# Last addition of a dilated-window attention: denominators and numerators in one tensor each, numerators a batch later

**Profiler page.** The page is one execution under the profiler, slowest core; times in us unless marked ns, Lnnn a source line. Parts: engine busy times, 40 slices in busy tenths (PEclk is TensorE's granted clock), DMA queues, the critical chain, the costliest instruction groups (busy, mean ns, idle before and its releaser), DMA issues.

```text
span 931.0 us, 15584 instructions; the slowest of 8 cores (929.3 to 931.0 us)
## 1 busy us (share of the span) xinstructions
PE 895.5 (96%) x5814; PEld 501.5 (54%) x5904; DVE 464.9 (50%) x670; ACT 371.3 (40%) x546; POOL 74.1 (8%) x86
## 2 busy tenths in 40 slices
PE   4999999999999999999999999999999999999995
PEld 2786765558585876455544444444444444444442
DVE  3233446645465544754575455544833333333686
ACT  0103348752556235856652222222322222222575
POOL 5000000000000000000000000000000000000266
PEclk9999999999999999999999999999999999999998
DMA  9996112111200212111222122112195222200384
GB/s 127 159 162 97 24 24 35 24 24 24 47 13 1 47 24 35 24 23 24 47 43 48 26 43 46 26 38 40 24 200 156 37 38 40 40 1 1 104 282 181
DMA packets 21674, 55.83 MB, mean 60 GB/s; under 512 B 1760, under 2 KB 9952, under 8 KB 21216
## 3 DMA queue, kind: packets, MB, share of 16 engines
q0 software_dynamic: 16560, 36.97, 25.1%
q1 hardware_dynamic: 4752, 17.33, 5.4%
q10 hardware_dynamic: 288, 0.52, 0.1%
HBM read 83.39 MB, written 8.39 MB: 99 GB/s over the span
## 4 chain that ended last, share of the span: by engine, by line
PE 92%; ACT 2%; issue 2%; DMA 1%; DVE 1%; POOL 0%; DVEq 0%; ACTq 0%; POOLq 0%
PE pp L434 85%; PE pp L661 4%; PE pp L633 3%; DMA xO<-xo 1%; ACT PT L639 1%; ACT Uacc L690 1%; DVE ys L854 0%; ACT rz L692 0%; DVE PT L648 0%; DVE ob L892 0%; ACT junk L871 0%; ACT KT L499 0%; DVE Uacc L680 0%; DVE sd L861 0%; DVE ob L912 0%
## 5 line engine op out<-in xcount | busy, mean ns | idle before, releaser
L434 PE MATMUL pp<-xO,wr 128*128 128x512 bf16 x2363 | 530.3, 379 | 5.5 <-issue 2.2
L434 PEld LDWEIGHTS pp<-xO,wr 128*128 128x128 bf16 x2432 | 234.9, 98 | 280.2 <-issue 3.2
L639 ACT ACTIVATE PT<-pp 128x1024 bf16<-128x1024 f32 x96 | 93.1, 1021 | 96.1 <-PE pp L633 96.0
L434 PE MATMUL pp<-wr,xO 128*128 128x256 bf16 x768 | 89.1, 277 | 13.9 <-DMA xO<-xo 12.8
L479 DVE CAST V<-pp 128x512 bf16<-128x512 f32 (+1 forms) x74 | 48.4, 655 | 90.2 <-PE pp L434 90.1
L434 PEld LDWEIGHTS pp<-wr,xO 128*128 128x128 bf16 x768 | 81.3, 120 | 20.8 <-issue 15.0
L345 POOL DMA_DIRECT2D wr<-ws x54 | 28.8, 534 | 754.5 <-PE pp L434 596.3
L682 DVE TENSOR_TENSOR Uacc<-Uacc,pp 128x512 f32<-128x512 f32 x64 | 53.4, 871 | 66.4 <-PE pp L661 62.8
L827 DVE TENSOR_TENSOR mS<-pp,gcS 128x512 f32<-128x512 f32 x32 | 22.1, 692 | 116.8 <-PE pp L434 116.8
L648 DVE TENSOR_TENSOR PT<-PT,mk_bf 128x1024 bf16<-128x1024 bf16 x96 | 65.3, 691 | 24.5 <-ACT PT L639 22.1
L499 ACT ACTIVATE KT<-pp 128x512 bf16<-128x512 f32 x72 | 40.9, 582 | 76.9 <-PE pp L434 76.8
(11 more groups left out here) (58 smaller groups left out, 660.7 us busy)
## 6 DMA issues: line engine op xcount, KB each, us to landing
wr<-ws POOLq DMA_DIRECT2D x42, 512.0 KB, 6.0
xt<-xtok SPq DMA_DIRECT2D x16, 512.0 KB, 6.9
out<-ob SPq DMA_DIRECT2D x15, 512.0 KB, 3.0
xH<-xh POOLq DMA_DIRECT2D x4, 1024.0 KB, 57.4
wr<-ws POOLq DMA_DIRECT2D x8, 384.0 KB, 5.9
xO<-xo POOLq DMA_DIRECT2D x4, 512.0 KB, 17.1
xO<-xo POOLq DMA_DIRECT2D x2, 1024.0 KB, 33.5
wo<-wo POOLq DMA_DIRECT2D x2, 1024.0 KB, 20.7
```

The lines of the kernel that those rows point to most:

```text
L434: inst = e.matmul(ps[bank][:, c0:c0 + n], lhs[k], rhs[k], start=(k == 0), stop=(k == len(lhs) - 1))
L639: S.add("act", lambda e: e.activation(out=PT[h][:, :], in_=pp[h][:, :], func=AF.Exp), writes=[("PT", h)], banks=[2 * h, 2 * h + 1])
```

**Timings so far.**

| What | Value |
|---|---|
| Time, median of 3 runs | 931.93 us (931.74 to 932.11) |
| Profiled execution, its own time | 932.53 us |
| Its span, slowest core | 931.0 us |
| TensorE busy | 895.5 us (96%) |
| VectorE busy | 464.9 us (50%) |
| ScalarE busy | 371.3 us (40%) |
| Logarithms, 64x512 (L690) | 32 of 629 ns |
| Inverses, 64x512 (L692) | 32 of 629 ns |
| Additions into Uacc, 128x512 (L682) | 64 of 871 ns |
| Product of inverse and gate, 128x512 (L698) | 16 of 689 ns |
| Products with U, 64x512 (L702) | 32 of 686 ns |

**Task.**

```python
proj = x @ w_in      # q | k | v | g_att | h | b | c | g_conv | gate logits
# three head groups, (window, dilation) = (128, 1), (512, 4), (2048, 16); 8 heads of 64 each
for each group: out_g = softmax(q k^T / 8 within the window) v ; lse_g = log-sum-exp of the scores
mix   = softmax over the three groups of lse_g
y_att  = ((sum_g mix_g * out_g) * silu(g_att)) @ w_att_out
y_conv = ((b * causal_conv3(c * h)) * silu(g_conv)) @ w_conv_out
merged = sigmoid(gate_c) * y_conv + sigmoid(gate_a) * y_att
return layer_norm(2 ** 0.25 * x + merged @ w_o)
```

**Change tried.** In the third step of a pair, VectorE no longer adds a whole bank into Uacc. It adds z of each head into one half of rz, right after that head's product with V, and U of each head into one half of a new tensor Uf, after the masks of the next batch. One logarithm, one inverse, one product with the gate and one product with U then serve both heads. The first two come after the first fill job of that next batch, the products in the middle of its fill.

```diff
+        Uf = at("Uf", take(2048), [128, 512], F32)
...
-            def invert(m):
...
-                for (z, ro, h) in zs:
-                    S.add("act", lambda e, z=z: e.activation(out=z, in_=z, func=AF.Ln),
-                          reads=[("Uacc", h, m)], writes=[("Uacc", h, m)])
-                    S.add("act", lambda e, z=z, ro=ro: e.activation(out=ro, in_=z, func=AF.Exp, scale=-1.0),
-                          reads=[("Uacc", h, m)], writes=[("rz", h)])
+            ROWS = (slice(0, 64), slice(64, 128))
+
+            def zadd(m, h, ub):
+
+                us, zs, sl = ROWS[h], ROWS[1 - h], slice(512 * m, 512 * (m + 1))
+                S.add("dve", lambda e: e.tensor_tensor(out=rz[us, :], in0=Uacc[zs, h, sl], in1=ps[ub][zs, :], op=ALU.add),
+                      reads=[("Uacc", h, m)], writes=[("rz", h)], banks=[ub])
+
+            def uadd(m, h, ub):
+                us, sl = ROWS[h], slice(512 * m, 512 * (m + 1))
+                S.add("dve", lambda e: e.tensor_tensor(out=Uf[us, :], in0=Uacc[us, h, sl], in1=ps[ub][us, :], op=ALU.add),
+                      reads=[("Uacc", h, m)], writes=[("Uf", h)], banks=[ub])
+
+            rzs = [("rz", 0), ("rz", 1)]
+
+            def invert():
+                S.add("act", lambda e: e.activation(out=rz[:, :], in_=rz[:, :], func=AF.Ln), reads=rzs, writes=rzs)
+                S.add("act", lambda e: e.activation(out=rz[:, :], in_=rz[:, :], func=AF.Exp, scale=-1.0), reads=rzs, writes=rzs)
...
-                      reads=[("rz", 0), ("rz", 1), ("gatt", m)], writes=[("rz", 0), ("rz", 1)])
-                for h in range(2):
-                    hs = slice(64 * h, 64 * h + 64)
-                    S.add("dve", lambda e, h=h, hs=hs: e.tensor_tensor(out=aT[hp][hs, sl], in0=Uacc[hs, h, sl], in1=rz[hs, :], op=ALU.mult),
-                          reads=[("Uacc", h, m), ("rz", h)], writes=[("aT", hp, h, m)])
+                      reads=rzs + [("gatt", m)], writes=rzs)
+                S.add("dve", lambda e: e.tensor_tensor(out=aT[hp][:, sl], in0=Uf[:, :], in1=rz[:, :], op=ALU.mult),
+                      reads=rzs + [("Uf", 0), ("Uf", 1)], writes=[("aT", hp, h, m) for h in range(2)])
...
-                mid = 0 if ui == 0 and jj == 0 else (len(chunks[jj]) + 1) // 2
-                for fn in chunks[jj][:mid]:
+                now, deferred[:] = list(deferred), []
+                for add, _, _ in now:
+                    add()
+                mid = (len(chunks[jj]) + 1) // 2
+                for i, fn in enumerate(chunks[jj]):
+                    if i == mid:
+                        for _, _, div in now:
+                            div()
                     fn()
-                late = ui == 2 and jj == 3 and s < 11
-                now, deferred[:] = list(deferred), []
-                if not late:
-                    for inv, _ in now:
-                        inv()
-                for fn in chunks[jj][mid:]:
-                    fn()
-                if late:
-                    for inv, _ in now:
-                        inv()
+                    if i == 0:
+                        for _, inv, _ in now:
+                            inv()
+                ubs = [pv(jj, 0)]
                 if ui != 2:
-                    for _, div in now:
-                        div()
-                for h in range(2):
-                    uevac(jj, h, pv(jj, h))
-                if ui == 2:
-                    for _, div in now:
-                        div()
-                if ui == 2:
-                    deferred.append((lambda jj=jj: invert(jj), lambda jj=jj: divide(jj)))
+                    uevac(jj, 0, ubs[0])
+                else:
+                    zadd(jj, 0, ubs[0])
+                ubs.append(pv(jj, 1))
+                if ui != 2:
+                    uevac(jj, 1, ubs[1])
+                else:
+                    zadd(jj, 1, ubs[1])
+                    deferred.append((lambda jj=jj, ubs=ubs: [uadd(jj, h, ubs[h]) for h in range(2)], invert, lambda jj=jj: divide(jj)))
```

More of the change, by code:

```diff
@@ L683, in uevac @@
                           reads=allu, writes=allu if d > 1 else [("Uacc", h, m)], banks=[ub])
-            def invert(m):
-                sl = slice(512 * m, 512 * (m + 1))
-                zs = ((Uacc[64:128, 0, sl], rz[0:64, :], 0), (Uacc[0:64, 1, sl], rz[64:128, :], 1))
-                for (z, ro, h) in zs:
-                    S.add("act", lambda e, z=z: e.activation(out=z, in_=z, func=AF.Ln),
-                          reads=[("Uacc", h, m)], writes=[("Uacc", h, m)])
-                    S.add("act", lambda e, z=z, ro=ro: e.activation(out=ro, in_=z, func=AF.Exp, scale=-1.0),
-                          reads=[("Uacc", h, m)], writes=[("rz", h)])
+            ROWS = (slice(0, 64), slice(64, 128))
[11 more added lines that the diff above has]
+                S.add("act", lambda e: e.activation(out=rz[:, :], in_=rz[:, :], func=AF.Exp, scale=-1.0), reads=rzs, writes=rzs)
             def divide(m):
```

**Outcome.** Run time stayed within half a per cent, up by 0.28%.

The changed kernel took 934.86 us (median of 9 runs) against 932.05 us for the kernel before on the same chips: a ratio of 1.0028, 95% interval 1.0018 to 1.0038. It is slower by 0.28%, about 2.6 us; the ratio is that of the fast runs, while each median also counts one slow run.

What follows compares the result with a forecast made beforehand. The prediction took TensorE, busy through 96% of the span, to bound the attention. From 931.9 us it took 3.0 us of gain and added 3.8 us of loss: about 932.7 us, range 929.0 to 936.0.

Steps and rivals of the forecast that it cites:

- The gain: Attention, before the product with V: two full-height ScalarE operations for four, one eviction ahead; about 3 us of 3.8 us.
- TensorE's named waits, 3.8 us: Largest reach of the change: 3.3 us before the product with V in two places, 0.5 us on the masked probabilities.
- The 0.5 us on the masked probabilities: TensorE's attention waits on the masked probabilities, 0.5 us, counted in what the change can reach at most.
- The loss: U held in PSUM until the next batch's masks are done, four banks rotating: 1.0, 1.6 and 1.2 us, 3.8 us lost.
- The batch that begins with the halo projection: One batch starting with a 0.55 us halo projection; U's bank is wanted about 1.2 us early.
- The four batches with two projections: They would wait before both products with V, some 0.4 us each, 1.6 us.
- The ten other batches: Batches with three or more projections; the third needs U's bank, losing some 0.1 us each, 1.0 us.
- the first projection's start: Put at 450.93; two projections, 3.5 us, find free banks, so TensorE wants U's bank at 454.4.
- the forecast's batch: Batch used for timing: second mask ends at 453.61, U's addition needs some 0.7 us more, to 454.3.
- VectorE's extra 0.7 us in a batch: Four half-height additions for two full ones and one product fewer; 0.7 us more, showing only in the tightest batches.
- the three outcomes: Whole kernel: faster by over 0.2%, chance 0.24; within 0.2%, 0.46; slower by over 0.2%, 0.30.

**Why the prediction was right about the place and wrong about the sum.**

**The cause of the loss.** The change leaves U in its PSUM bank until VectorE has done both masks of the next batch, with only four banks in rotation for projections and products with V. TensorE, which is busy nearly all the time, runs into those banks. This delay costs 6.7 us: with the additions of U put back right behind those of z, and all else of the change kept, the stretch of attention from the first scores to those of the last batch fell from 390.85 to 384.34 us, the last batch got back 0.17 us, and the kernel took 928.73 us, 0.46% less than the kernel before where the change as made takes 0.28% more.

**The gain was mis-sized: 3.0 us forecast, 4.2 us there to be had.** The forecast took TensorE's named waits, 3.8 us, as the bound and some of it as gained. It is right that ScalarE's four half-height operations held up the evictions behind them. Without any wait on U, the batches behind the two tight steps (first and third pair of heads, two or three projections to a batch) fell from 8.54 to 6.73 us each, and the last batch of each of these steps from 5.31 to 5.01 us: 3.6 us and 0.6 us. The bound was too low: the view of waits named 3.3 us of this, and the other 0.9 us show only in the lengths of the batches. The 0.5 us on the masked probabilities, which the bound included, stayed.

With the additions of U at once, splitting the two full-height operations back into four at the same place cost 5.1 us (933.83 against 928.73 us) and left nothing of the gain: that kernel took as long as the kernel before within the noise, a ratio of 1.0007. So moving the work behind the first eviction is not enough without merging it. Whether merging is enough without the move is not shown. A third difference was not separated either: the kernel before took its logarithms in place in Uacc, and VectorE's additions into Uacc waited 3.6 us for them, in four places.

A logarithm over 64 partitions took 629 ns and one over 128 took 626 ns. The Trainium skill, page "ScalarE: Activation LUTs", section "Rules for kernel authors", budgets about 0.3 us for an activation whose bias is read through a pointer and 0.83 ns for each element, an estimate of 0.72 us for 512 elements in each partition. The activations here are given no bias; the trace has 0.63 us for both heights, less than the budget, and the same for half as many partitions.

**The loss was mis-sized: 3.8 us forecast, 6.7 us measured.** This is the term that failed, and most of the miss lies in one of its three parts. Each loss is measured against the kernel with the additions of U at once.

- The batch that begins with the halo projection was forecast to lose 1.2 us and lost 1.5 us, the largest single loss: the third projection stood 1.34 us for the addition of U, and the addition stood behind the second mask. Moving only the halo projection behind two full ones took 1.0 us of it away, with VectorE's work unchanged.
- The four batches with two projections were forecast to lose 0.4 us each, 1.6 us, and lost 0.42 to 0.45 us, 1.75 us. This part was right.
- The ten other batches, with three or more projections, were forecast to lose 0.1 us each, 1.0 us, because the addition of U would end just about when TensorE wants the bank. They lost 3.4 us. This is the step that failed.

Six of the ten, in the second and the last pair of heads, lost 0.16 to 0.39 us each, 1.25 us in all. The forecast took the first projection's start from a matmul row at 450.93 that holds 31 of the 32 matmuls. The trace of the kernel before has the weight loads of all 32:

```profile
450.70 6.59 PEld L434 LDWEIGHTS pp<-xO,wr 128*128 128x128 bf16 x32 [0.16 <-issue]
```

So the projection began at about 450.7, and by the forecast's own reckoning TensorE wants the bank at 454.2 instead of 454.4, ahead of the addition's end at 454.3. In the halo batch TensorE went on at 463.26, about 0.13 us after the first addition's end, and that comes on top.

The other four, the three-projection batches in the tight steps and right behind them, lost 0.45 to 0.81 us each, 2.2 us in all. There the product with U of the batch before and the two z additions stand ahead of the masks on VectorE, almost without a gap. In the kernel after:

```profile
158.02 0.62 PE L634 MATMUL pp<-QT,KT 64*128 64x128 bf16 x12
158.16 0.69 DVE L710 TENSOR_TENSOR aT<-Uf,rz 128x512 bf16<-128x512 f32 x1
158.57 3.63 PE L435 MATMUL pp<-xO,wr 128*128 128x512 bf16 x16
...
159.02 1.40 DVE L691 TENSOR_TENSOR rz<-Uacc,pp 64x512 f32<-64x512 f32 x2 [0.17 <-DVE aT L710]
160.46 1.29 DVE L649 TENSOR_TENSOR PT<-PT,mk_bf 128x1024 bf16<-128x1024 bf16 x2
...
161.66 1.39 DVE L696 TENSOR_TENSOR Uf<-Uacc,pp 64x512 f32<-64x512 f32 x2
...
162.48 1.89 PE L435 MATMUL pp<-xO,wr 128*128 128x512 bf16 x8 [0.29 <-DVE Uf L696]
```

The second mask ends 3.73 us after the batch's first scores, at 161.75, where the forecast's batch, one with four projections, has 3.45 us, from its first scores at 450.16 to 453.61. The addition of U comes that much later, and TensorE's third projection waits for it. The forecast said that VectorE's extra 0.7 us in a batch would show in the tightest batches, and gave it no time of its own.

**VectorE's load is not the cause by itself.** The kernel with the additions at once does as many half-height additions, of 685 ns each, and TensorE has no wait on them. In the tight steps of the kernel as changed it added to the loss, because it puts the masks later, and with them the read of the bank that is held.

**The outcome.** Gain and loss were forecast to cancel within 0.8 us, 932.7 us; they came to 4.2 less 6.7, +2.5 us in attention, and the whole kernel to about +2.6 us. The mechanism, the bank and the worst batch were foreseen; the sizes were not. Gain and loss were both forecast too low, by 1.2 and 2.9 us, so part of the error cancelled, and that is luck. Of the three outcomes the likeliest, within 0.2%, was missed: +0.28%, interval 0.18 to 0.38%, is the one that was given 0.30.

**What to carry to other kernels.**

Adding up two half-height operations into one full-height one is worth its time where other work queues behind them: at the same place in the queue two full-height operations in place of four saved 5.1 us here. Putting off the read of a PSUM bank is not free when that bank is in a short rotation: count how long the free banks last at the pace of the fullest engine, for the shortest jobs that can come first, and compare it with the end of the whole queue ahead of the read. Check also that the row from which the pace is read holds every matmul: one record missing at its head moved the moment by 0.2 us here. The tensor that takes U was free in time, and with the bank read at once TensorE had no wait for it.

**What the runs showed of the hardware.**

An addition on VectorE over 64 partitions whose accumulator and PSUM input lie in the other half from its output took 685 ns (z, L691), as long as one that stays in its half (U, L696, 682 ns), and a product over 128 partitions took 692 ns against 686 ns over 64. So crossing from one half to the other cost nothing here, and half of the partitions saved nothing.
